# Casts ahead of squares, a selection chain in pairs of steps, and the last output pieces in another order, in a hybrid decoder layer on 8 cores

### What is the reference?

```python
hn = rmsnorm(x, norm_g)
proj = hn @ w_in + b_in                      # D_MODEL 2048, 16 heads of 128 in 4 groups
(q, kc, vc, ks, vs, kw, vw, g_nsa, z_attn, u, c_c, c_b, z_conv, g_merge) = jnp.split(proj, cuts, axis=-1)
kcb, vcb = compress_blocks(kc, ...), compress_blocks(vc, ...)   # MLP on blocks of 32, stride 16
o_cmp, p_cmp = compressed_attention(q, kcb, vcb)
idx = select_blocks(p_cmp, S)                # top 8 of 32 key blocks of 64, per query and group
o_sel = selected_attention(q, ks, vs, idx)
o_win = window_attention(q, kw, vw)          # window 512
o_attn = gb[0] * o_cmp + gb[1] * o_sel + gb[2] * o_win
y_attn = (o_attn * silu(z_attn)) @ p_attn
y_conv = (short_conv(u, c_b, c_c, conv_w, conv_b) * silu(z_conv)) @ p_conv
y = gm[0] * y_attn + gm[1] * y_conv
out = rmsnorm(x + y @ w_o, final_g)
```

### What was edited?

There are four edits. In ScalarE's loop over the first chunks, the casts of a chunk come ahead of its square instead of behind it; only one chunk, n = 10, has both. In VectorE's item loop, the chain of a unit whose forerunner does not select (the first selecting unit of each of the four groups) runs its steps 0 and 1 in one item, 2 and 3 in the next, and 4 in the third, instead of one step per item; the other chains stay. For the last output tile, VectorE scales columns 1792 to 2048 first instead of last, and SyncE stores its three pieces in that order. ScalarE issues the store of columns 1024 to 1792, which it has scaled itself, from its own queue.

```diff
             for n, i in enumerate(of_seg("kc", "vc")):
+                for half in cast_before.get(n, ()):
+                    cast(*half)
                 for tt in stat_before.get(n, ()):
                     stat_ops(tt)
-                for half in cast_before.get(n, ()):
-                    cast(*half)
...
             act.activation(out=resid[:, 7, 1024:1792], in_=resid[:, 7, 1024:1792], func=AF.Identity,
                            scale=stat[:, 47:48]).then_inc(s_ls, 1)
+            act.wait_ge(s_ls, 1)
+            act.dma_start(out=outd[896:1024, 1024:1792], in_=resid[:, 7, 1024:1792]).then_inc(d_out, 16)
...
                 for k in range(5):
-                    if selects(u + 1) and cmp_values_at(u, j - 1 - k):
+                    if selects(u + 1) and cmp_values_at(u, j - 1 - (k if selects(u) else k // 2)):
                         chain_step(u + 1, k)
...
             dve.wait_ge(s_frs, 8)
+            dve.wait_ge(s_lg, 3)
+            dve.tensor_scalar(out=resid[:, 7, 1792:2048], in0=wk[:, 1024:1280], scalar1=stat[:, 47:48], scalar2=None,
+                              op0=ALU.mult).then_inc(s_fsc, 1)
             for lo in (0, 512):
                 dve.tensor_scalar(out=resid[:, 7, lo:lo + 512], in0=resid[:, 7, lo:lo + 512], scalar1=stat[:, 47:48],
                                   scalar2=None, op0=ALU.mult).then_inc(s_fsc, 1)
-            dve.wait_ge(s_lg, 3)
-            dve.tensor_scalar(out=resid[:, 7, 1792:2048], in0=wk[:, 1024:1280], scalar1=stat[:, 47:48], scalar2=None,
-                              op0=ALU.mult).then_inc(s_fsc, 1)
...
-            for n, lo, hi in ((15, 0, 512), (16, 512, 1024), (None, 1024, 1792), (17, 1792, 2048)):
-                if n:
-                    sp.wait_ge(s_fsc, n)
-                else:
-                    sp.wait_ge(s_ls, 1)
+            for n, lo, hi in ((15, 1792, 2048), (16, 0, 512), (17, 512, 1024)):
+                sp.wait_ge(s_fsc, n)
                 sp.dma_start(out=outd[896:1024, lo:hi], in_=resid[:, 7, lo:hi]).then_inc(d_out, 16)
```

### What did one profiled run look like?

How to read it: one execution, slowest core, us unless ns; L and a number is a source line. 1 busy time by engine, 2 the same in 40 slices (tenths; PEclk the granted TensorE clock), 3 DMA queues, 4 the chain that set the end, 5 groups by cost and what they waited for, 6 DMA issues and landing times.

```text
span 1863.9 us, 33063 instructions; the slowest of 8 cores (1856.7 to 1863.9 us)
## 1 busy us (share of the span) xinstructions
PE 1829.9 (98%) x12055; PEld 1064.0 (57%) x12098; DVE 623.3 (33%) x1625; ACT 565.6 (30%) x941; POOL 191.4 (10%) x332
## 2 busy tenths in 40 slices
PE   7999999999999999999999999999999999999998
PEld 6745475675675675654445555555444444444787
DVE  3620024564565556561113332233111111111235
ACT  5721225655656654652120011110111000111013
POOL 0001011111112111111001000000000000000100
PEclk9999999999999999999999999999999999999999
DMA  9936424213223223345433433433434434434944
GB/s 295 272 61 100 69 39 71 52 35 74 56 39 71 51 41 63 77 85 93 87 72 70 88 69 70 89 70 70 89 68 77 82 68 85 74 70 101 245 105 159
DMA packets 75212, 165.53 MB, mean 89 GB/s; under 512 B 37552, under 2 KB 41136, under 8 KB 71088
## 3 DMA queue, kind: packets, MB, share of 16 engines
q0 software_dynamic: 31456, 105.35, 32.3%
q1 hardware_dynamic: 43600, 58.07, 10.8%
HBM read 253.85 MB, written 8.59 MB: 141 GB/s over the span
## 4 chain that ended last, share of the span: by engine, by line
PE 92%; DMA 4%; DVE 1%; SPq 1%; issue 1%; ACT 0%; DVEq 0%; ACTq 0%
PE psum L409 92%; DMA sel<-sb_selbT 1%; DMA sb_hT<-wpan 1%; DMA sb_R<-xctx 1%; SPq L1236 1%; DMA sb_keep<-sel 1%; PE psum L420 0%; SPq L1282 0%; DVE sb_KV L1064 0%; DVE sb_oc L1002 0%; SPq L1230 0%; DVE sb_hT L1128 0%; ACT sb_R L657 0%; ACT sb_pan L668 0%; ACT sb_KV L668 0%
## 5 line engine op out<-in xcount | busy, mean ns | idle before, releaser
L409 PE MATMUL psum<-sb_hT,sb_pan 128*128 128x512 bf16 (+5 forms) x4256 | 872.4, 354 | 6.6 <-DVE sb_KV L1028 3.4
L409 PEld LDWEIGHTS psum<-sb_hT,sb_pan 128*128 128x128 bf16 x4288 | 409.7, 98 | 381.9 <-issue 6.2
L409 PE MATMUL psum<-sb_hT,sb_KV 128*128 128x512 bf16 (+4 forms) x2173 | 409.7, 349 | 3.7 <-ACT sb_KV L668 3.6
L409 PEld LDWEIGHTS psum<-sb_hT,sb_KV 128*128 128x128 bf16 x2176 | 207.7, 98 | 200.0 <-issue 6.2
L409 PE MATMUL psum<-sb_R,sb_KV 128*128 128x512 bf16 (+1 forms) x1320 | 318.3, 348 | 0.4
L679 ACT ACTIVATE sb_KV<-psum,sb_cA 128x512 f32<-128x512 f32 (+2 forms) x144 | 92.3, 641 | 688.8 <-PE psum L409 688.6
L765 ACT ACTIVATE sb_pT<-psum 128x512 bf16<-128x512 f32 x392 | 234.0, 597 | 207.1 <-PE psum L409 204.6
L409 PE MATMUL psum<-sb_KV,sb_pT 128*128 128x129 bf16 x1728 | 168.9, 220 | 5.0 <-DVE sb_pT L1018 4.6
L409 PEld LDWEIGHTS psum<-sb_KV,sb_pT 128*128 128x128 bf16 x1728 | 131.8, 98 | 69.7 <-issue 7.5
L1116 DVE TENSOR_TENSOR sb_KV<-psum,sb_KV 128x512 f32<-128x512 f32 x64 | 44.3, 691 | 372.3 <-PE psum L409 372.3
L409 PEld LDWEIGHTS psum<-sb_R,sb_KV 128*128 128x128 bf16 x1328 | 130.0, 98 | 66.3
(11 more groups left out here) (109 smaller groups left out, 984.3 us busy)
## 6 DMA issues: line engine op xcount, KB each, us to landing
sb_pan<-wpan POOLq DMA_DIRECT2D x120, 512.0 KB, 7.1
sb_KV<-wpan POOLq DMA_DIRECT2D x74, 512.0 KB, 7.1
sb_R<-xctx SPq DMA_DIRECT2D x8, 1024.0 KB, 10.4
sb_KV<-xctx SPq DMA_DIRECT2D x8, 1024.0 KB, 10.5
sb_hT<-xctx SPq DMA_DIRECT2D x8, 1024.0 KB, 22.2
out<-sb_hT SPq DMA_DIRECT2D x14, 512.0 KB, 3.3
sb_hT<-wpan SPq DMA_DIRECT2D x6, 1024.0 KB, 17.9
sb_R<-wpan POOLq DMA_DIRECT2D x6, 512.0 KB, 32.4
```

The lines of the kernel that those rows point to most:

```text
L409: return pe.matmul(out, lhsT=lhsT, rhs=rhs, start=start, stop=stop, skip_group_check=True)
```

### What were the times without the change?

| what | before |
|---|---|
| median of 3 runs | 1866.77 us (1864.66 to 2033.51) |
| the profiled execution, its own time | 1865.42 us |
| its span, slowest core (core 0) | 1863.9 us (other cores from 1856.7) |
| granted TensorE clock by core, share of full | 0.995 to 0.998 |
| TensorE matmul busy | 1829.9 us (98%) |
| VectorE busy | 623.3 us (33%) |
| ScalarE busy | 565.6 us (30%) |
| chain that ended last | TensorE 92%, DMA 4%, VectorE 1% |

### What was predicted before the run?

The prediction took TensorE to bound the kernel, busy 98% of the span; 3.6 (cast) + 4.0 (masks) + 0.3 (end) = 7.9 us off the slowest core, 1866.8 to about 1859 us, range 1854 to 1865.

### Faster or slower?

New time over old: 0.9954, so close to no change.

| | before | changed |
|---|---|---|
| median | 1866.72 us | 1859.0 us |
| ratio, 95% interval | | 0.9954 [0.994, 0.9968] |
| profiled execution, slowest core | 1863.9 us (core 0) | 1857.5 us (core 5) |
| profiled execution, fastest core | 1856.7 us (core 6) | 1849.2 us (core 7) |
| mean of the eight spans | 1859.7 us | 1852.4 us |

The kernel got 0.46% faster by the ratio, 8.6 us with an interval of 6.0 to 11.2 us, and 7.7 us in the medians of five. One execution of before (2033.5 us) and two of the changed kernel (2005.8 and 2090.8 us, with the cores of one die at a granted clock of 0.87 to 0.92) count in the medians and not in the ratio.

What follows compares the result with a forecast made beforehand.

Steps and rivals of the forecast that it cites:

- The cast: At 52 us, casting the last panel half before ScalarE's square ends TensorE's standstill: 3.6 us.
- That TensorE bounds the kernel, and only its waits count: TensorE busy 98% of the span; a moved instruction counts only if ending its wait or behind its last matmul.
- The masks: TensorE waits 4.6 us in four places for a mask; paired selection steps remove nearly all, counted as 4.0 us.
- The end: After 1800 us, ScalarE requesting its own piece starts the last request about 0.5 us sooner; counted as 0.3 us.
- The way to the other side: TensorE only reaches in-flight tiles and panels sooner; earlier chain steps delay VectorE's evictions by the masks' gain: about 1867 us.

### Why the total was right and its terms were not

**What gave the gain.** The cast. With only ScalarE's cast of the last half panel moved ahead of the square, the mean of the eight cores' spans (the mean core) fell by 5.2 us and the ratio was 0.9965 [0.9937, 0.9993]. With everything but that move (selection steps in pairs and the new end) the mean core fell by 2.3 us, ratio 0.9989 [0.9979, 0.9999]. All together gave 7.7 us in the medians and 8.6 by the ratio, where 7.9 had been forecast: 3.6 for the cast, 4.0 for the masks, 0.3 for the end. The first term was too small and the second too large; that the total held is luck.

**That TensorE bounds the kernel, and only its waits count.** Right. It is busy 99% of the span of the changed kernel, and the stretch that no edit touches, from its 5801st weight load to the last, is 1109.8 us in every kernel that was traced.

**The cast: 3.6 us forecast, 5.2 to 5.6 measured.** The mechanism was right: the half panel had landed by then, the cast ran in ScalarE's idle time (47.72 to 49.62 us on core 0) and the square lost nothing, for it still waited 1.27 us for its tile. ScalarE takes its work in the order of its program: before, the cast stood behind a square that sat 2.90 us waiting for data. The Trainium skill ("PSUM — Partial Sum Buffer", section "Engine vs sequencer instructions") calls its queue a strict FIFO, and the rows agree. The size was wrong, because only the wait was counted. Behind the wait TensorE worked at a granted clock of 0.50, and the same 16 matmuls took 5.20 us on core 0 and 3.61 on core 3, which kept full clock. This was to be read in the very row that the forecast quoted. By the start times of the weight loads, mean of eight cores, moving the cast gave 4.0 us before that chunk and 1.5 us in it and the next. Where TensorE was kept at work with 54 throwaway matmuls while the cast stayed late, none of eight cores showed the low clock, and in the three traced kernels without them 17 of 24 did, behind 2.6 to 4.0 us of idle time; seven kept full clock, behind 2.9 to 3.9 us. The Trainium skill ("TensorE: Matmul & The Clock Gate", "The HAM clock gate") says that the array falls to half clock when idle; the 17 agree, the seven show that idle time of this length does not always bring it. Keeping TensorE at work gave no time in all, ratio 1.0001 [0.9991, 1.0011]; beside the kernel with only the end changed, whose cast is as late, its trace won 1.5 us at the cast and lost 1.7 us where TensorE waits for masks.

**The masks: 4.0 us forecast, 1.2 to 2.3 measured.** That nearly all 4.6 us of TensorE's wait for masks would go, once the selection steps run in pairs, is the step that failed most. That wait fell from 2.6 to 0.5 us in the mean of the eight cores between the two profiles; over all traces it was 1.6 to 2.6 us in the four kernels without pairs and 0.5 to 1.0 us in the three with them, 1.2 us less in the mean. And the 4.6 us came from one core, the slowest of one execution; the others had waited 0.9 to 4.4 us. A wait that depends on a trip through DRAM differs from core to core and from run to run, and the worst core of one profile was taken for the usual one. In attention, kernels with steps in pairs took 481.0 to 481.5 us, those without 481.6 to 483.3; with the cast moved in both, the pairs took 1.6 us off the mean core. The 2.3 us are the upper bound: in that kernel three of eight cores fell to half clock behind the cast, against seven before.

The waits lie at four places, the first selecting unit of each of the four groups, and the pairs helped at the first three only. There the mean core loses 2.4 us without pairs and 0.9 with them, counted against the fastest core of any kernel; at the fourth it loses 1.0 without and 1.4 with.

The fourth place has a second wait, for VectorE's queue. On core 5 of the changed kernel, slowest there, the timeline reads:

```profile
708.73 1.10 SPq L1288 DMA_DIRECT2D sb_keep<-sel  x2
...
713.76 0.43 DVE L1020 TENSOR_TENSOR sb_pT<-sb_pT,sb_keep 128x512 bf16<-128x512 bf16 x1 [2.67 <-DMA sb_keep<-sel]
...
722.94 0.38 PE L409 MATMUL psum<-sb_hT,sb_pan 128*128 128x512 bf16 x1 [3.39 <-DVE sb_KV L1030]
```

VectorE stands 2.67 us for a mask that lands late; 9 us later TensorE waits 3.39 us for an eviction that stands in VectorE's queue. Core 0 of the same execution had its mask in time and waited 1.54 us there. In the kernel before it was core 0 that waited 3.4 us at this place. The mean over the cores is 2.1 us in both kernels, so the change neither made nor cured it; that the late mask is what lengthens it was read from these timelines, not tried.

This wait, too, can cost more than its length. Two windows of core 5 of the changed kernel; the columns are length, busy time (and count) of PE, weight loads, DVE, ACT and POOL, granted clock, DMA share and GB/s:

```profile
719.50:723.00 3.50, 0.11 (x2) 0.09 (x1) 3.29 (x11) 0.00 (x0) 1.65 (x3) 1.00 0.34 40
724.00:727.00 3.00, 3.00 (x11) 1.34 (x10) 1.73 (x7) 0.60 (x2) 0.00 (x0) 0.50 1.09 208
```

The granted clock is 0.50 behind the wait, and from weight load 5601 to 5801 this core takes 4.7 us longer than core 0, though its waits there are only 2.5 us longer (1.9 for the eviction, 0.6 for masks). Of the 56 traced cores of all seven kernels, 16 show the half clock here; against the fastest core of any kernel they lose 3.3 us at this place in the mean, the others 0.3. In five of the seven kernels the slowest core, whose time is the metric, is one of the 16.

**The end: 0.3 us forecast, nothing measured.** From the last weight load to the end it takes 8.3 us before and 8.4 changed; the new end alone gave 0.9997 [0.9987, 1.0008]. In the runs with only the end changed the mean core was 0.6 us lower, but the trace of that kernel shows an end as long as before, 8.3 us. The end of core 5 of the changed kernel:

```profile
1852.02 0.16 DVE L1154 RECIPROCAL sb_stat<-sb_stat 128x1 f32<-128x1 f32 x1 [0.62 <-ACT sb_stat L833]
1852.34 0.94 ACT L838 ACTIVATE sb_hT<-sb_hT,sb_stat 128x768 f32<-128x768 f32 x1 [0.41 <-DVE sb_stat L1154]
1852.36 0.35 DVE L1157 TENSOR_SCALAR sb_hT<-sb_KV,sb_stat 128x256 f32<-128x256 f32 x1 [0.17 <-DVE sb_stat L1154]
1852.63 0.88 DVE L1160 TENSOR_SCALAR sb_hT<-sb_hT,sb_stat 128x512 f32<-128x512 f32 x2
1852.79 1.30 SPq L1312 DMA_DIRECT2D out<-sb_hT  x3
1853.35 0.38 ACTq L841 DMA_DIRECT2D out<-sb_hT  x1
```

The last request does end sooner, 2.07 us behind the start of the reciprocal (1854.09 - 1852.02), where on core 0 before it ended 2.63 us behind it (1861.13 - 1858.50). But the packets of the 1 MB run from 1853.57 to 1856.66 us, that is 1.55 to 4.64 us behind the reciprocal; on core 5 before it was 1.6 to 4.6. The transfer, 3 us for 1 MB, sets the end, and it starts no sooner, because the first request leaves at the same distance (0.77 us, before 0.83).

**The way to the other side,** that TensorE would only come sooner to data still in flight: it did not happen. Of the 5.6 us gained at the cast, all but 0.2 us are still there 1500 weight loads later in the mean of the cores. That the earlier selection steps would delay VectorE's evictions by as much as the masks gain did not happen either: the longest wait for an eviction in attention is 2.1 us in the mean before and after.

### What carries over to other kernels?

A wait of a busy TensorE costs its length and, often, a stretch at half clock behind it: look at the count and time of the matmuls just behind the wait before pricing it. On an engine with a fixed program, put work whose data is there ahead of work that still waits for data, above all if another engine stands behind the former. Look for the same pair, a wait and half clock behind it, on the slowest core of several profiles: here it set the slowest core in five of seven. Filling a wait with throwaway matmuls kept the clock and gained no time. Price a wait that hangs on a transfer by the mean over all cores, not by the slowest core of one profile, and price an end that drains through the DMA engines by when its first byte leaves, not its last request.

### What was not expected of the hardware?

The length of the idle time alone did not say whether the clock fell. With the selection steps in pairs and the new end but the cast still behind the square, cores with waits of 2.6, 2.7 and 3.3 us fell to 0.50, and two cores with 3.7 us did not; in the kernel before, the core that kept full clock had waited longest, 3.9 us. Where it fell, it stayed low for 3.4 or 6.8 us by the granted clock, and the stretch between weight loads 425 and 457, just behind the wait, took 5.6 to 7.3 us instead of 4.3.
